# Differential attention heads: squares and scaling of the head norm on GpSimd, gamma in the copy behind the transposes

### Which function is being tuned?

```python
def rms_norm(x, g):
    xf = x.astype(jnp.float32)
    y = xf * lax.rsqrt(jnp.mean(jnp.square(xf), axis=-1, keepdims=True) + LN_EPS)
    return (y * g.astype(jnp.float32)).astype(x.dtype)

def diff_attention(q, k, v, lam_vecs, lambda_init, subln_g):
    ...
        p = jax.nn.softmax(jnp.where(allowed, s, NEG_INF), axis=-1)
        a = p[:, 0] - lam * p[:, 1]
        return jnp.einsum('bhqk,bkhe->bqhe', a.astype(v.dtype), v)
    ...
    return rms_norm(o, subln_g) * (1.0 - lambda_init)
```

### Which lines change?

The squares are taken by GpSimd in two halves of 512 columns into the same buffer, and VectorE sums each half. The scaling by the reciprocal root is taken by GpSimd as two products of 128x512 with the root broadcast along the head's 128 values. Gamma, until now a row of 128 numbers on all partitions, becomes one number per partition, and is multiplied in where the transposed outputs are copied out of PSUM. Waits are added where buffers now pass between engines.

```diff
@@ -350,7 +350,7 @@
     w_up_d = din("w_up", [D, 4096])
     w_dn_d = din("w_down", [4096, D])
     lam_d = din("lamb", [128, 256])
-    subg_d = din("subg", [128, 128])
+    subg_d = din("subg", [128, 1])
     bt_d = din("bt", [8, 128, 256])
     btc_d = din("btc", [128, 16])
     lnp_d = din("lnp", [3, 2, 128, D])
...
@@ -488,7 +488,7 @@
         at(m_sp)
         ring4 = bf16(4096)
         at(m_sp + 16384)
-        gbc = f32(128)
+        gcol = f32(8)[:, 0:1]
 
         ring = ring + [ring3, ring4]
         xn = [xn0, xn1]
...
@@ -601,7 +602,7 @@
             e.dma_start(out=cb, in_=cb_d).then_inc(s_cb, 16)
             e.dma_start(out=posi, in_=pos_d).then_inc(s_pos, 16)
             e.dma_start(out=lamt, in_=lam_d).then_inc(s_lamin, 16)
-            e.dma_start(out=gbc, in_=subg_d).then_inc(s_gin, 16)
+            e.dma_start(out=gcol, in_=subg_d).then_inc(s_gin, 16)
             e.dma_start(out=lnt, in_=lnt_d).then_inc(s_lnt, 16)
             e.wait_ge(s_sin, 3)
             for g in range(NG):
...
@@ -645,6 +646,7 @@
 
         @block.gpsimd
         def _(e):
+            done_masks, done_squares, done_norms = [0], [0], [0]
             order = [0]
 
             def step(i):
...
@@ -693,6 +695,11 @@
                 elif k == "V" and masks(it[1]):
                     m = it[1]
                     emptied(e, ("A", m))
+                    done_masks[0] += len(masks(m))
+                    if done_squares[0]:
+                        e.wait_ge(s_ysq, done_squares[0])
+                    if done_norms[0]:
+                        e.wait_ge(s_y16, done_norms[0])
                     if m < N_DIFF:
                         p32 = ptp[place(m)][64:128, :, :].bitcast(F32).rearrange("p t (k n) -> p t k n", k=2)
                         e.memset(p32[:, :, :, 0:32], 0.0).then_inc(s_msk, 1)
...
@@ -700,6 +707,29 @@
                         p32 = ptp[place(m)][0:64, :, :].bitcast(F32)
                         for _, at_, j0, j1 in masks(m):
                             e.memset(p32[:, :, (at_ + 576 - j0) // 2:(at_ + j1 - j0) // 2], 0.0).then_inc(s_msk, 1)
+                elif k == "sq":
+                    g = it[1]
+                    n = DIFF_SEQ.index(g)
+                    emptied(e, ("do", g, 3))
+                    if done_masks[0]:
+                        e.wait_ge(s_msk, done_masks[0])
+                    for q in range(2):
+                        yf = yb[g % 2][:, q, :, :].rearrange("p h e -> p (h e)")
+                        if n:
+                            e.wait_ge(s_ss, 2 * n - 1 + q)
+                        e.tensor_tensor(ysq[:, 512 * q:512 * q + 512], yf, yf, ALU.mult).then_inc(s_ysq, 1)
+                    done_squares[0] += 2
+                elif k == "nm":
+                    g = it[1]
+                    n = DIFF_SEQ.index(g)
+                    e.wait_ge(s_rs, n + 1)
+                    if n >= 2:
+                        ready(e, ("dt", [u for u in DIFF_SEQ[:n] if u % 2 == g % 2][-1]))
+                    e.wait_ge(s_msk, done_masks[0])
+                    for q in range(2):
+                        r = rsd[g % 2][:, 4 * q:4 * q + 4].unsqueeze(2).to_broadcast([128, 4, 128])
+                        e.tensor_tensor(y16[g % 2][:, q, :, :], yb[g % 2][:, q, :, :], r, ALU.mult).then_inc(s_y16, 1)
+                    done_norms[0] += 2
                 elif k == "af":
                     affine(it[1], it[2])
                 elif k == "l3" and NORM3[it[1]] != "v":
...
@@ -835,7 +865,7 @@
                 elif k == "dt":
                     g = it[1]
                     b = claim(it)
-                    e.wait_ge(s_y16, DIFF_SEQ.index(g) + 1)
+                    e.wait_ge(s_y16, 2 * DIFF_SEQ.index(g) + 2)
                     y = y16[g % 2]
                     done(transposes(b, [y[:, q, h, :] for h in range(4) for q in range(2)]), it)
 
...
@@ -1036,7 +1066,7 @@
                     empties(e.copy(QKT[:, 8 + hp, G * 512:(G + 1) * 512], PS[b][:].bitcast(BF16)[:, 0:512]), it)
                 elif k == "rs":
                     for g in it[1:]:
-                        e.wait_ge(s_ss, DIFF_SEQ.index(g) + 1)
+                        e.wait_ge(s_ss, 2 * DIFF_SEQ.index(g) + 2)
                         step(e.activation(rsd[g % 2], ssd[g % 2], AF.Ln, scale=1.0 / 128.0, bias=epsc))
                         ordered()
                         e.activation(rsd[g % 2], rsd[g % 2], AF.Exp, scale=-0.5).then_inc(s_rs, 1)
...
@@ -1167,6 +1197,9 @@
             def diff_combine(g, h):
                 b = ready(e, ("do", g, h))
                 y = yb[g % 2]
+                n = DIFF_SEQ.index(g)
+                if h == 0 and n >= 2:
+                    e.wait_ge(s_y16, 2 * [DIFF_SEQ.index(u) for u in DIFF_SEQ[:n] if u % 2 == g % 2][-1] + 2)
                 ordered()
                 step(e.reciprocal(rz, ov[:, :, 0:258].rearrange("p t (q e) -> p t q e", q=2)[:, :, :, 128]))
                 ordered()
...
@@ -1231,7 +1264,7 @@
                     e.wait_ge(s_lx, 2)
                     step(e.scalar_tensor_tensor(neglam, e2, -LAMBDA_INIT, e1, ALU.add, ALU.subtract))
                     e.wait_ge(s_gin, 16)
-                    step(e.tensor_scalar(gbc, gbc, 1.0 - LAMBDA_INIT, None, ALU.mult))
+                    step(e.tensor_scalar(gcol, gcol, 1.0 - LAMBDA_INIT, None, ALU.mult))
                 elif k == "bt":
                     e.wait_ge(s_btin, 16)
                     e.wait_ge(s_btcin, 16)
...
@@ -1282,13 +1315,13 @@
                         diff_combine(g, h)
                 elif k == "sq":
                     g = it[1]
-                    emptied(e, ("do", g, 3))
-                    yf = yb[g % 2].rearrange("p q h e -> p (q h e)")
-                    ordered()
-                    step(e.tensor_tensor(ysq, yf, yf, ALU.mult))
-                    ordered()
-                    e.reduce_sum(ssd[g % 2], ysq.rearrange("p (x e) -> p x e", x=8), mybir.AxisListType.X).then_inc(s_ss, 1)
-                    e.wait_ge(s_ss, DIFF_SEQ.index(g) + 1)
+                    n = DIFF_SEQ.index(g)
+                    if n >= 2:
+                        e.wait_ge(s_rs, n - 1)
+                    for q in range(2):
+                        e.wait_ge(s_ysq, 2 * n + q + 1)
+                        e.reduce_sum(ssd[g % 2][:, 4 * q:4 * q + 4], ysq[:, 512 * q:512 * q + 512].rearrange(
+                            "p (x e) -> p x e", x=4), mybir.AxisListType.X).then_inc(s_ss, 1)
                 elif k == "V" and closes(it[1]):
                     key = group_of(it[1])
                     n = scored_group.index(key[1:])
...
@@ -1305,26 +1338,12 @@
                     G, hp = it[1:]
                     b = ready(e, it)
                     empties(e.tensor_copy(QKT[:, 8 + hp, G * 512:(G + 1) * 512], PS[b][:].bitcast(BF16)[:, 0:512]), it)
-                elif k == "nm":
-                    g = it[1]
-                    n = DIFF_SEQ.index(g)
-                    e.wait_ge(s_rs, n + 1)
-                    if n >= 2:
-                        ready(e, ("dt", DIFF_SEQ[n - 2]))
-                    ordered()
-                    for q in range(2):
-                        for h in range(4):
-                            i = e.scalar_tensor_tensor(y16[g % 2][:, q, h, :], yb[g % 2][:, q, h, :],
-                                                       rsd[g % 2][:, 4 * q + h:4 * q + h + 1], gbc, ALU.mult, ALU.mult)
-                            if q + h < 4:
-                                step(i)
-                    i.then_inc(s_y16, 1)
-                    e.wait_ge(s_y16, n + 1)
                 elif k == "dt":
                     g = it[1]
                     b = ready(e, it)
-                    empties(e.tensor_copy(QKT[:, 0:4, g * 256:(g + 1) * 256],
-                                          PS[b][:].bitcast(BF16).rearrange("p (h t) -> p h t", h=4)), it)
+                    empties(e.tensor_scalar(QKT[:, 0:4, g * 256:(g + 1) * 256],
+                                            PS[b][:].bitcast(BF16).rearrange("p (h t) -> p h t", h=4), gcol, None,
+                                            ALU.mult), it)
 
                 elif k in ("wo", "vo"):
                     t = it[1]
...
@@ -1445,7 +1464,7 @@
     c_h2 = np.where(np.arange(128)[:, None] < 64, np.float32(MASK_NEG), c_h)
     btc = np.ascontiguousarray(np.concatenate([c_h, c_h2], axis=1), dtype=np.float32)
     lamb = np.ascontiguousarray(np.broadcast_to(f(diff_lambda)[0].reshape(1, 256), (128, 256)))
-    subg = np.ascontiguousarray(np.broadcast_to(f(subln_g)[0][None, :], (128, 128)))
+    subg = f(subln_g)[0].reshape(128, 1)
     lnp = np.stack([np.stack([np.broadcast_to(f(g)[0][None, :], (128, D)),
                               np.broadcast_to(f(b)[0][None, :], (128, D))])
                     for g, b in ((ln1_g, ln1_b), (ln2_g, ln2_b), (ln3_g, ln3_b))])
```

More of the change, by code:

```diff
@@ L526, in build_program @@
         s_msk = sem("diff_masked")
+        s_ysq = sem("diff_squares")
         s_ss = sem("diff_sums")
```

### Where does the old version spend its time?

The page is one execution under the profiler, slowest core; times in us unless marked ns, Lnnn a source line. Parts: engine busy times, 40 slices in busy tenths (PEclk is TensorE's granted clock), DMA queues, the critical chain, the costliest instruction groups (busy, mean ns, idle before and its releaser), DMA issues.

```text
span 1149.6 us, 19244 instructions; the slowest of 8 cores (1146.2 to 1149.6 us)
## 1 busy us (share of the span) xinstructions
PE 1039.3 (90%) x6912; PEld 531.9 (46%) x6912; DVE 603.5 (52%) x938; ACT 500.2 (44%) x622; POOL 316.2 (28%) x252
## 2 busy tenths in 40 slices
PE   3999998998978667799999899999999999999994
PEld 1454455554755334444444344444444444444441
DVE  3345335445465766665656555943333333335897
ACT  2443455564656568825466865400320022013342
POOL 3345300000110000006609694930000000000686
PEclk9999999999989857899999999999999999999997
DMA  9902702020664840030003402140431135020122
GB/s 144 221 4 37 111 1 38 2 38 1 97 88 75 181 149 3 1 111 1 1 1 40 71 1 37 38 74 3 71 52 22 28 47 74 1 37 19 74 91 111
DMA packets 40811, 63.13 MB, mean 55 GB/s; under 512 B 2192, under 2 KB 28176, under 8 KB 40720
## 3 DMA queue, kind: packets, MB, share of 16 engines
q0 software_dynamic: 31760, 38.28, 22.7%
q1 hardware_dynamic: 8960, 23.63, 6.0%
HBM read 89.68 MB, written 8.39 MB: 85 GB/s over the span
## 4 chain that ended last, share of the span: by engine, by line
PE 75%; DVE 12%; issue 6%; ACT 5%; DMA 1%; DVEq 1%; POOL 0%; ACTq 0%; POOLq 0%
PE psall L730 58%; PE psall L818 5%; PE psall L789 3%; PE psall L936 3%; PE psall L797 2%; PE psall L830 1%; PE psall L736 1%; DMA arena<-x 1%; DVE psall L1277 1%; DVE arena L1317 1%; DVE arena L1394 1%; ACT arena L1032 1%; ACT arena L1057 1%; DVE arena L1290 1%; DVE arena L1288 1%
## 5 line engine op out<-in xcount | busy, mean ns | idle before, releaser
L730 PE MATMUL psall<-arena 128*128 128x512 bf16 (+1 forms) x3584 | 778.5, 375 | 23.5 <-ACT arena L1012 5.4
L730 PEld LDWEIGHTS psall<-arena 128*128 128x128 bf16 x3584 | 347.0, 98 | 417.5 <-issue 35.2
L1090 ACT ACTIVATE arena<-psall 128x1024 f32<-128x1024 f32 x64 | 65.2, 1023 | 301.0 <-PE psall L730 300.5
L1369 DVE TENSOR_TENSOR arena<-arena 128x1024 bf16<-128x1024 f32 x64 | 106.9, 1682 | 110.1 <-ACT arena L1090 110.0
L1027 ACT ACTIVATE arena<-psall 128x1024 bf16<-128x1024 f32 (+1 forms) x144 | 132.5, 975 | 65.7 <-PE psall L789 65.4
L671 POOL TENSOR_TENSOR arena<-arena 128x1024 f32<-128x1024 f32 x32 | 82.3, 2572 | 90.4 <-ACT arena L1062 90.4
L1394 DVE TENSOR_TENSOR arena<-arena,psall 128x1024 f32<-128x1024 f32 x47 | 57.3, 1220 | 71.3 <-PE psall L730 71.2
L818 PE MATMUL psall<-arena 128*128 128x129 bf16 x1088 | 79.1, 224 | 9.3 <-DVE arena L1178 7.9
L1032 ACT ACTIVATE arena<-psall 128x1024 bf16<-128x1024 f32 (+1 forms) x72 | 69.7, 1001 | 29.6 <-DVE psall L1277 29.5
L673 POOL TENSOR_TENSOR arena<-arena 128x1024 f32<-128x1024 f32 x32 | 79.8, 2493 | 4.9 <-POOL arena L671 0.4
L818 PEld LDWEIGHTS psall<-arena 128*128 128x128 bf16 x1088 | 65.6, 100 | 29.9 <-issue 27.6
(11 more groups left out here) (117 smaller groups left out, 833.1 us busy)
## 6 DMA issues: line engine op xcount, KB each, us to landing
arena<-x SPq DMA_DIRECT2D x4, 2048.0 KB, 10.3
arena<-w_up POOLq DMA_DIRECT2D x8, 1024.0 KB, 13.0
arena<-w_down POOLq DMA_DIRECT2D x8, 1024.0 KB, 10.5
out<-arena SPq DMA_DIRECT2D x15, 512.0 KB, 2.6
arena<-w_in POOLq DMA_DIRECT2D x6, 1024.0 KB, 13.5
arena<-x POOLq DMA_DIRECT2D x16, 256.0 KB, 20.0
arena<-lnp SPq DMA_DIRECT2D x3, 1024.0 KB, 8.3
arena<-arena SPq DMA_DIRECT2D x32, 64.0 KB, 6.0
```

The lines of the kernel that those rows point to most:

```text
L730: i = e.matmul(out, lhs, rhs, start=n == 0, stop=n == len(pairs) - 1)
L1090: empties(e.activation(rl[n % 2].rearrange("p (t n) -> p t n", t=2), pspair(b), AF.Relu), it)
L1369: e.tensor_tensor(HID[G][:, 2 * jj:2 * jj + 2, :], r2, r2, ALU.mult).then_inc(s_sq, 1)
```

### What were the times without the change?

| | |
|---|---|
| median of 3 runs | 1152.73 us (1151.68 to 1156.57) |
| profiled execution: span of its slowest core | 1149.6 us |
| spans of the eight cores | 1146.2 to 1149.6 us |
| TensorE busy | 1039.3 us (90%) |
| VectorE busy | 603.5 us (52%) |
| ScalarE busy | 500.2 us (44%) |
| GpSimd busy | 316.2 us (28%) |
| chain that ended last | TensorE 75%, VectorE 12%, issue 6%, ScalarE 5% |

### Faster or slower?

New time over old: 0.9899, so faster.

The kernel with the change takes 0.9899 of the time before (95% interval 0.986 to 0.9938): 11.6 us less on 1152.28 us. Its undisturbed runs took 1139.86 and 1142.66 us; two more, in which one die or both showed a lower clock, are left out of the comparison. The profiled execution spans 1138.3 us on its slowest core, against 1149.6 us before.

The account below looks back on a forecast made before the run. TensorE was taken as the bound over most of the stretch, VectorE mattering where TensorE waits for it; at the chunk-head handover a dependent chain. 4.5 plus 3.5 us made 8 us off, 1144.5 us, range 1137 to 1152.

Parts of the forecast that it names:

- VectorE sheds about 27 us, GpSimd takes 41 us: Norm, eight blocks: VectorE loses 4.0 us of squares and scalings per block, less added costs; GpSimd gains about 5.1 per block.
- the halved sums: Norm on VectorE: summing in two halves was estimated to cost 0.2 us more per block than the 1.22 us sum.
- the copy with gamma: Copy of the transposed outputs, now multiplying by gamma: may take VectorE 0.4 us more per block.
- the 1.27 us that stood for a product: GpSimd's time for a 128x512 tensor product, taken from the profile rows; four operations per block gave about 5.1 us.
- 4.5 us at the handover from the differential to the chunked heads: Last pair to chunk heads: VectorE sheds about 7 us; 4.5 us gain claimed with the rest of the chain unchanged.
- the discount: At the handover to the chunk heads: about 7 us shed by VectorE was counted as only 4.5 us gained.
- 3.5 us at the other three handovers: Elsewhere TensorE waits 4.0 us for fill copies and 7.9 for combining heads; the norm's part, 3.5 us, should go.
- The sums reach ScalarE no later: Norm: the sum of squares reaches ScalarE no later than before, as half the squares run beside the sums.
- The way to the slower side: GpSimd needs twice 1.27 us, masks late, TensorE waits 5 us at four pairs: about 1165 us; slower by over 0.5%: 0.09.

### Why was the prediction right in the main, and where its terms were off?

The main cause of the measured 11.6 us: VectorE works strictly in program order, and the norm's squares and scalings stood in its queue in front of copies and bias additions that TensorE and ScalarE were waiting for. GpSimd, nearly idle at that time (0.73 us busy in the 33 us of the last handover), does them beside the rest. Moving the scaling alone made the kernel 9.4 us faster with ScalarE's wait for the sums unchanged at 9.9 us. Leaving the move in place and holding VectorE 16.1 us with products nobody reads gave 7.3 us back, though GpSimd's results were as early as before those products were added. So the larger part is the hold of the queue, not an earlier norm. An earlier norm has a smaller part: scores waited 2.5 us for exponentials that stood in ScalarE's queue behind the norm's root and its wait for the sums, and with the squares alone moved that wait was gone. How the 5.2 us of the squares, moved alone, divide between the two stays open.

- *VectorE sheds about 27 us, GpSimd takes 41 us.* VectorE: 26.0 us (squares, sums, scalings and copies took 42.5 us together before, sums and copies 16.5 us after); over the whole program its busy time fell by 22 us, so other operations took some 4 us more. Its parts were off and largely cancelled: eight scalings in a row take 2.18 us, not eight times 0.35, as they overlap; the halved sums cost 0.10 us more instead of 0.2 and the copy with gamma 0.07 us more instead of 0.4, two estimates without a row behind them. GpSimd: 33 us, as an operation took 1.03 us, not 1.27; the 1.27 us that stood for a product is the time of an addition of two different tensors.
- *4.5 us at the handover from the differential to the chunked heads.* Mis-sized: the lead over the kernel before grew by 7.0 us there, and with the norm of the last pair put back on VectorE the kernel lost 6.2 us. The chain bias, exponential, scores took over nearly all of the 7 us that VectorE shed; the discount had no ground in the rows. The clock had little part in it: over the same work it was granted at 0.55 before and 0.59 after, and TensorE's busy time fell by about 1 us of nearly 8.
- *3.5 us at the other three handovers.* The most mis-sized term: the lead was 7.3 us when the differential heads were done, and with the last pair put back the kernel was still 5.4 us faster. Only waits of TensorE that named VectorE were counted. Of the two, the wait for the fill copy (of a projection, out of PSUM) went (4.0 us before, none after), and the wait for the combining of heads did not (7.9 us before, 9.2 after). Two things were left out. Behind the wait at the second handover, from pair (6,1) to pair (5,2), TensorE ran eight matmuls in 3.18 instead of 1.89 us. And the scores waited for exponentials that ScalarE held back until the sums had come (2.5 us from 190 to 345 us before; no such row after).
- *The sums reach ScalarE no later.* Held, and more: its wait for them fell from 9.9 to 8.2 us, and the first pair's last sum ended 3.6 us behind its last combining, before 5.3. The forecast gave that no gain; the scores' wait just named is where it shows.
- *The way to the slower side: GpSimd twice as slow beside VectorE, masks late.* Did not come: in the changed kernel GpSimd kept 1.03 us, and no wait of TensorE names its zeroing. Where the two meet there it is VectorE that pays: a two-number product in the combining of heads took up to 1.03 us where it mostly takes 0.23, but only three in 26 met GpSimd on core 2. The other way round was seen too, if far from twice: with the scaling alone moved, three GpSimd products on each core that began while VectorE was squaring took 1.39 to 1.46 us.
- *Sum.* 8 us forecast, 11.6 us measured (1144.5 against 0.9899 of 1152.28, or 1140.6 us), inside the range of 1137 to 1152. The place of the gain was right; that the number lies inside is owed to the width of the range, as both terms were too small, 4.5 for 7.0 and 3.5 for 7.3 us. Against these two wins, 1.5 us go back later by the medians of the spans. On three of eight cores, the slowest among them, the cross-attention takes 111.7 us instead of 109.4, with a clock of 0.89 around 645 us where it was 1.00; the rest was not followed up.

### What carries over to other kernels?

Read an in-order engine by what stands behind each of its instructions, not by its busy share: VectorE was 52% busy here, and 16 us of idle work in the wrong place of its queue cost 7.3 us. Size such a hold past the point where the other buffers run dry, and count what follows the wait: the matmuls at the lower clock and the engines further down. To compare a stage before and after, take the same work and not the same window of time: once a kernel is 7 to 14 us ahead, the same window shows other work. Work moved to GpSimd was cheap here beside VectorE's copies out of PSUM, and dear beside VectorE operations that take both inputs from SBUF.

### What did the hardware show that was not expected?

While GpSimd ran its products on SBUF (1.03 us each), VectorE's products of two SBUF operands took 0.55 to 1.12 us, 1.005 on average, instead of 0.35, and its scaling of two numbers per partition 0.92 us on average instead of 0.24. Its sums (0.683 us in overlap, 0.675 without) and its copies from PSUM (0.69 us either way) did not change, and GpSimd lost at most 0.06 us per operation. The other side can pay as well: with the scaling alone moved, three GpSimd products per core began 0.7 us into a VectorE square and took 1.39 to 1.46 us, while the squares kept their 1.22 us. The Trainium skill, "SBUF — State Buffer", section "Who interferes with whom", says that a VectorE instruction with two SBUF inputs contends with a GpSimd instruction that reads SBUF, and that a sum never does on this chip. The trace agrees: 1005 against 345 ns for the first, 683 against 675 ns for the second.

GpSimd's operation on two tensors of 128x512 took 1.03 us with one tensor squared or with a broadcast factor, and 1.27 us in the rotary stage, where two different tensors are added; which of the differences counts was not tried.
